# First modulation as 1-column matmuls with stationary weights, in four blocks, with h of the first two tiles made block by block

**Trace summary.** The page is one execution under the profiler, slowest core; times in us unless marked ns, Lnnn a source line. Parts: engine busy times, 40 slices in busy tenths (PEclk is TensorE's granted clock), DMA queues, the critical chain, the costliest instruction groups (busy, mean ns, idle before and its releaser), DMA issues.

```text
span 2304.6 us, 38375 instructions
## 1 busy us (share of the span) xinstructions
PE 2242.3 (97%) x14760; PEld 2007.8 (87%) x14760; DVE 1632.8 (71%) x2331; ACT 1234.9 (54%) x1729; POOL 75.0 (3%) x143
## 2 busy tenths in 40 slices
PE   3999999999999999999999999999999999999999
PEld 2888999988888888999988889899888898898888
DVE  7888777678778887677685667666756676667655
ACT  4444567564446446585554465656544555565443
POOL 0100000000000100000000000000000000000000
PEclk9999999999999999999999999999999999999999
DMA  8887465547666875655555546334555463344552
GB/s 321 298 290 270 166 226 178 199 159 282 253 239 218 284 282 187 221 189 215 192 202 198 182 160 207 147 128 166 195 186 183 150 240 140 137 165 176 190 187 104
DMA packets 79509, 467.32 MB, mean 203 GB/s; under 512 B 10080, under 2 KB 10800, under 8 KB 33168
## 3 DMA queue, kind: packets, MB, share of 16 engines
q1 hardware_dynamic: 58480, 389.12, 47.2%
q0 software_dynamic: 19312, 71.74, 8.8%
q10 hardware_dynamic: 1584, 4.62, 0.5%
HBM read 458.56 MB, written 1.05 MB: 199 GB/s over the span
## 4 chain that ended last, share of the span: by engine, by line
PE 88%; ACT 4%; DVE 4%; issue 1%; DMA 1%; ACTq 1%; DVEq 1%
PE ps L811 21%; PE ps L526 17%; PE ps L528 16%; PE ps L527 16%; PE ps L813 10%; DVE wlo L1716 2%; PE ps L640 2%; DMA adat<-in_ada 1%; PE ps L654 1%; PE ps L687 1%; ACT merged L1270 1%; DVE hx L1820 1%; ACT whi L1156 1%; PE ps L606 0%; PE ps L596 0%
## 5 line engine op out<-in xcount | busy, mean ns | idle before, releaser
L1716 DVE TENSOR_TENSOR wlo<-raw,whi 128x2048 fp32r<-128x2048 f32 x360 | 823.7, 2291 | 208.9 <-ACT whi L1156 195.2
L1156 ACT ACTIVATE whi<-raw 128x2048 fp32r<-128x2048 f32 x359 | 686.2, 1913 | 223.5 <-PE ps L528 219.4
L811 PE MATMUL ps<-hx,whi 128*128 128x512 f32 x2112 | 749.8, 399 | 5.3 <-DVE hx L1820 3.7
L813 PE MATMUL ps<-hx,wlo 128*128 128x256 f32 x2112 | 593.4, 281 | 0.0
L811 PEld LDWEIGHTS ps<-hx,whi 128*128 128x128 f32 x2112 | 397.7, 188 | 105.2 <-issue 4.7
L526 PE MATMUL ps<-hx,whi 128*128 128x256 f32 (+1 forms) x1424 | 410.8, 288 | 1.1 <-DVE wlo L1716 1.1
L527 PE MATMUL ps<-hx,whi 128*128 128x256 f32 (+1 forms) x1424 | 402.6, 283 | 0.0
L528 PE MATMUL ps<-hx,wlo 128*128 128x256 f32 (+1 forms) x1424 | 402.6, 283 | 0.0
L813 PEld LDWEIGHTS ps<-hx,wlo 128*128 128x128 f32 x2112 | 399.7, 189 | 2.1
L526 PEld LDWEIGHTS ps<-hx,whi 128*128 128x128 f32 (+1 forms) x1424 | 272.1, 191 | 7.8 <-issue 4.8
L527 PEld LDWEIGHTS ps<-hx,whi 128*128 128x128 f32 (+1 forms) x1424 | 272.4, 191 | 0.2
(11 more groups left out here) (276 smaller groups left out, 2944.5 us busy)
## 6 DMA issues: line engine op xcount, KB each, us to landing
raw<-in_w SPq DMA_DIRECT2D x360, 1024.0 KB, 4.9
adat<-in_ada POOLq DMA_DIRECT2D x128, 512.0 KB, 4.7
raw<-in_ada SPq DMA_DIRECT2D x4, 512.0 KB, 8.3
blk<-in_block POOLq DMA_DIRECT2D x2, 926.5 KB, 5.4
set_a<-set_b SPq DMA_DIRECT2D x24, 64.0 KB
x<-in_x POOLq DMA_DIRECT2D x1, 1024.0 KB, 10.2
raw<-in_ada ACTq DMA_DIRECT2D x2, 512.0 KB, 14.3
set_b<-in_ada SPq DMA_DIRECT2D x2, 512.0 KB, 12.6
```

The costliest lines, as they stand in the source:

```text
L811: mm(ps[:, bank + i, :].rearrange("p (a s) -> p a s", a=2), whi[:, slot, col:col + P], hx[:, :, k, :], start=(k == 0), stop=False)
L813: last = mm(ps[:, bank + i, 0:S], wlo[:, slot, col:col + P], hhi[:, k, :], start=False, stop=(k == KD - 1))
L1156: A(whi[:, slot, :], raw[:, slot, :], ACT.Copy).then_inc(*T.counts("hi_ready"))
L1716: tt(wlo[:, slot, :], raw[:, slot, :], whi[:, slot, :].bitcast(F32), ALU.subtract)\
```

**Timings so far.**

| | before |
|---|---|
| time, median of 3 runs | 2306.53 us (2305.97 to 2306.6) |
| profiled execution, its own time | 2306.26 us |
| its span | 2304.6 us |
| TensorE matmul busy | 2242.3 us, 97% of the span |
| VectorE busy | 1632.8 us, 71% |
| ScalarE busy | 1234.9 us, 54% |
| chain that ended last | TensorE 88%, ScalarE 4%, VectorE 4%, DMA 1% |

**Task.**

```
mod   = silu(c) @ ada_w + ada_b          # c: 1024; per sublayer 3 x 1024 values: shift, scale, gate
h     = rmsnorm(x) * norm_pre * (1 + scale) + shift
y     = (silu(h @ w_gate) * (h @ w_up)) @ w_down
x     = x + 0.5 * (1 + gate) * norm_post * rmsnorm(y)
```

**Modification.** The host stores the first 16 units in another order: block b of four units holds the weights for outputs 2b, 2b+1 (shift) and 8+2b, 9+2b (scale), each unit with 256 of the 1024 inputs on its partitions (two halves of 128 inputs by 512 outputs). TensorE multiplies each 128 x 128 piece of them as stationary operand with one column of silu(c) and adds up in PSUM, 8 products a unit. c comes in as 8 columns beside the constants (`ccol`) and gets a Silu of its own. VectorE adds the bias, applies `norm_pre` and hands on two pieces of shift and scale at a time. ScalarE and VectorE make h in four blocks of two pieces, and TensorE takes the first two weight tiles by pieces between the blocks of the modulation (`first_gate_up`). The loads are put in another order on the two queues, with the second weight tile earlier, and some use other buffers. The row squares and the Sin of the tables move to other places in the order.

```diff
@@ sync
-            sp.dma_start(cact[:, :], cin.partition_broadcast(P)).then_inc(s_c, 16)
-            for i in (0, 3):
-                sp.dma_start(first_ada[i], ada[i]).then_inc(s_first[i], 16)
-            sp.dma_start(raw[:, 0, :], w[0]).then_inc(sems["raw_full0"], 16)
-            for i in (6, 9, 12):
-                sp.dma_start(first_ada[i], ada[i]).then_inc(s_first[i], 16)
-            for i in (13, 14, 15):
-                sp.wait_ge(sems["first_used"], i - 10)
-                sp.dma_start(first_ada[i], ada[i]).then_inc(s_first[i], 16)
-            for j, used in ((1, 2), (2, 15)):
-                sp.wait_ge(sems["first_used"], used)
-                sp.dma_start(raw[:, j, :], w[j]).then_inc(sems[f"raw_full{j}"], 16)
+            first(0)
+            first(2)
+            sp.dma_start(cact[:, :], cin.partition_broadcast(P)).then_inc(s_c, 16)
+            sp.dma_start(raw[:, 0, :], w[0]).then_inc(sems["raw_full0"], 16)
+            first(5)
+            sp.dma_start(raw[:, 1, :], w[1]).then_inc(sems["raw_full1"], 16)
+            for i in (11, 12, 13, 14, 15):
+                sp.wait_ge(sems["first_used"], i - 8)
+                first(i)
+            sp.dma_start(raw[:, 2, :], w[2]).then_inc(sems["raw_full2"], 16)
@@ tensor
+            def first_units(b):
+                bank = 2 + b % 2
+                if b >= 2:
+                    pe.wait_ge(sems["first_mods"], b - 1)
+                for q in range(4):
+                    i = 4 * b + q
+                    pe.wait_ge(s_first[i], 16)
+                    for o in range(4):
+                        for j in range(2):
+                            at = CONSTS["ccol"][0] + 2 * q + j
+                            col = j * 512 + o * P
+                            last = mm(ps[:, bank, o:o + 1], first_ada[i][:, col:col + P], const[:, at:at + 1],
+                                      start=(q == 0 and j == 0 and o == 0), stop=(q == 3 and j == 1), skip_group_check=True)
+                    last.then_inc(sems["first_used"], 1)
...
+            def first_gate_up():
+                T.n["g_chunks"] += 1
+                a = tile()
+                pe.wait_ge(*T.next("h_ready", 2))
+                pieces_wide(4, a, (0, 1))
+                first_units(2)
+                pe.wait_ge(*T.next("h_ready", 2))
+                pieces_wide(4, a, (2, 3))
+                b = tile()
+                pieces_wide(6, b, (0, 1, 2, 3))
+                first_units(3)
+                pe.wait_ge(*T.next("h_ready", 2))
+                pieces_wide(4, a, (4, 5))
+                pieces_wide(6, b, (4, 5))
+                pe.wait_ge(*T.next("h_ready", 2))
+                pieces_wide(4, a, (6, 7)).then_inc(*T.counts("tile_used"))
+                pieces_wide(6, b, (6, 7)).then_inc(*T.counts("tile_used"))
+                fresh_h[0] = False
...
+            first_units(0)
             turn_rows()
+            first_units(1)
@@ scalar
-            for i in (1, 2, 4, 5, 7, 8, 10, 11):
+            for i in (1, 3, 4, 6, 7, 8, 9, 10):
                 act.dma_start(first_ada[i], ada[i]).then_inc(s_first[i], 16)
             act.wait_ge(s_pos, 32)
+            A(c("ccol"), c("ccol"), ACT.Silu).then_inc(*T.counts("c_ready"))
...
+            def first_begin():
+                act.wait_ge(*T.next("mods_ready"))
+                for b in range(4):
+                    act.wait_ge(sems["first_mods"], b + 1)
+                    pair_begin(modf[:, 0, 8:16], modf[:, 0, 0:8], b)
+                    if b == 0:
+                        act.wait_ge(sems["ang_ready"], 1)
+                        A(tables2[:, :, :], tables2[:, :, :], ACT.Sin).then_inc(sems["tab_ready"], 1)
+                        use_ln_exp()
+                    elif b == 1:
+                        act.wait_ge(sems["raw_full1"], 16)
+                        A(whi[:, 1, :], raw[:, 1, :], ACT.Copy).then_inc(sems["hi_ready"], 1)
@@ vector
+            def first_block(b):
+                v.drain()
+                v.wait_ge(sems["first_used"], 4 * b + 4)
+                bank = 2 + b % 2
+                for half in range(2):
+                    at = 2 * b + 8 * half
+                    tt(modf[:, 0, at:at + 2], ps[:, bank, 2 * half:2 * half + 2], p1(0, "ada_b", at, 2), ALU.add)
+                v.drain()
+                stt(out=modf[:, 0, at:at + 2], in0=modf[:, 0, at:at + 2], scalar=1.0, in1=p1(0, "norm_pre", 2 * b, 2),
+                    op0=ALU.add, op1=ALU.mult).then_inc(sems["first_mods"], 1)
...
-            v.wait_ge(*T.next("c_ready"))
-            for i in range(16):
-                v.wait_ge(s_first[i], 16)
-                nc.vector.tensor_tensor_reduce(first_ada[i], first_ada[i], cact[:, :], 1.0, 0.0, ALU.mult, ALU.add,
-                                               modc[:, 0, i:i + 1]).then_inc(*T.counts("first_used"))
-                if i == 3:
-                    v.wait_ge(s_x, 16)
-                    for j in range(3):
-                        v.nop().then_inc(*T.counts("x_ready"))
-                    square_last()
-                elif i == 9:
-                    split_low()
-                elif i == 11:
-                    unit_rows()
+            v.wait_ge(s_x, 16)
+            T.n["x_ready"] += 3
+            square_last()
             v.wait_ge(s_load, 16 * N_LOADS)
+            v.wait_ge(s_const, 16)
+            unit_rows()
+            split_low()
+            first_block(0)
+            v.wait_ge(*T.next("c_ready", 2))
...
-                        shift_scale(0, 0)
                         new_gain()
-                    sublayer_begin()
+                        parts((0, 1))
+                        first_block(1)
+                        parts((2, 3))
+                        split_low()
+                        first_block(2)
+                        parts((4, 5))
+                        first_block(3)
+                        parts((6, 7))
+                    else:
+                        sublayer_begin()
@@ gpsimd
+            g.wait_ge(s_x, 16)
+            g.nop().then_inc(sems["x_ready"], 3)
             g.wait_ge(sems["first_used"], 16)
```

More of the change, by code:

```diff
@@ L60 @@
 for _name, _w in [("ident", 128), ("inv1024", 128), ("negmask", 256), ("cmask", 30), ("cmask01", 30),
-                  ("invf", 1), ("rsign", 1), ("eps", 1), ("lam_init", 4)]:
+                  ("invf", 1), ("rsign", 1), ("eps", 1), ("lam_init", 4), ("ccol", 8)]:
     CONSTS[_name] = (_at, _at + _w)
@@ L271, in build @@
         names = ["raw_full0", "raw_full1", "raw_full2", "hi_ready", "lo_ready", "tile_used",
-                 "ada_full0", "ada_full1", "ada_used", "c_ready", "block1_over", "gt_ready", "first_used",
+                 "ada_full0", "ada_full1", "ada_used", "c_ready", "block1_over", "gt_ready", "first_used", "first_mods",
                  "x_ready", "sq_ready", "bank_done", "bsq_ready", "ga_rms", "gb_rms", "xsq_ready", "x_rms", "u_ready", "u1_ready", "tr_ready",
@@ L380, in build @@
         cmpl = bufB[:, 0, 0:240]
[L384 to L389, removed]
+        first_ada = [t.rearrange("p a s -> p (a s)") for t in
+                     (merged[:, 0:4, :], merged[:, 4:8, :], set_b[:, 0:4, :], set_b[:, 4:8, :], set_b[:, 8:12, :],
+                      ff[:, :, :], set_a[:, 16:20, :])]
+        first_ada += [adat[:, 0, :], adat[:, 1, :], tables[:, :, :].rearrange("p a s -> p (a s)"), blk[:, 0:D]]
+        first_ada += first_ada[2:7]
         class Instance:
@@ L419, in _, with first @@
         def _(sp):
+            def first(i):
+                sp.dma_start(first_ada[i], ada[i]).then_inc(s_first[i], 16)
+            first(0)
+            first(2)
             sp.dma_start(cact[:, :], cin.partition_broadcast(P)).then_inc(s_c, 16)
-            for i in (0, 3):
-                sp.dma_start(first_ada[i], ada[i]).then_inc(s_first[i], 16)
             sp.dma_start(raw[:, 0, :], w[0]).then_inc(sems["raw_full0"], 16)
-            for i in (6, 9, 12):
-                sp.dma_start(first_ada[i], ada[i]).then_inc(s_first[i], 16)
-            for i in (13, 14, 15):
-                sp.wait_ge(sems["first_used"], i - 10)
-                sp.dma_start(first_ada[i], ada[i]).then_inc(s_first[i], 16)
-            for j, used in ((1, 2), (2, 15)):
-                sp.wait_ge(sems["first_used"], used)
-                sp.dma_start(raw[:, j, :], w[j]).then_inc(sems[f"raw_full{j}"], 16)
+            first(5)
[4 more added lines that the diff above has]
+            sp.dma_start(raw[:, 2, :], w[2]).then_inc(sems["raw_full2"], 16)
             T = Tally(sp, sems)
@@ L840, in down, with pieces_wide, ffn @@
                 last.then_inc(*T.counts("tile_used"))
-            def ffn(gate=None):
-                gate_up()
+            def first_units(b):
[12 more added lines that the diff above has]
+                    last.then_inc(sems["first_used"], 1)
+            def pieces_wide(bank, slot, pieces):
+                for k in pieces:
+                    for i in range(2):
+                        col = k * 256 + i * P
```

(50 more changed lines are left out.)

**Effect.** The kernel now needs 1.2% more time.

| | before | after |
|---|---|---|
| time, median | 2306.57 us (4 runs: 2305.97, 2306.53 and 2306.6 us, and one that took 5648.3 us) | 2333.18 us (2331.36 to 2335.01, 4 runs) |
| ratio, 95% interval | | 1.0116 [1.0104, 1.0129] |
| span of the profiled execution | 2304.6 us | 2333.1 us |
| first matmul of the third weight tile | 57.34 us | 84.26 us |
| first matmul of the first attention scores | 275.7 us | 303.0 us |

The kernel is 26.6 us slower, and 26.9 us of shift are there when the second weight tile ends (84.26 - 57.34 us). At the first attention scores it is 27.3 us.

A forecast was written before the change was run, and what follows sets the result against it. The chain ahead of the first FFN tile was taken to run through the loads; 36.3 us, 12 pairs, units 12 to 15, 16 pairs and h end the second tile at 52.1 us, saving 5.2 us: 2301.3 us, range 2298.5 to 2305.2.

The forecast's parts named there:

- The loads would land as before: Ahead of the first FFN tile: same bytes on the same two queues, so the last units land at 34.8 us again.
- A record of such a product costs 0.06 us, a unit 0.96 us: TensorE's modulation products: priced from 32 records with 15 moving columns in 1.9 us; about twice that where TensorE is slow.
- TensorE would get fast after the first units: TensorE in the first two tiles: 12 pairs take 4.2 us at the fast pace, 6.2 us if seven or so are slow.
- most of the products would hide beneath the loads: Sixteen units ahead of and between the first tiles' pairs: 15 to 31 us on TensorE, most of it hidden beneath the loads.
- Units 8 to 11 done at 36.3 us: Third block of modulation products on TensorE: finished at 36.3 us, with the last units' loads landing at 34.8 us.
- 12 pairs: First two weight tiles, after units 8 to 11: 4.2 us at the fast pace, 6.2 us if seven or so are slow.
- units 12 to 15: Last four units of modulation products on TensorE, after the 12 pairs: 3.9 us.
- the last 16 pairs: End of the first two weight tiles on TensorE: 5.6 us, plus 0.5 us for h of the last block.
- The strongest way to the other side: Rival: TensorE stays at 0.64 us a pair, with idle gaps; second tile ends near 62 us, 2311 us; slower had 0.08.
- What is saved before the second tile ends reaches the end of the span: From its first real tile at 43.9 us TensorE is busy without a break, so the 5.2 us saved should reach the end.
- h in four blocks would shorten the path: First two tiles: pairs run between blocks, 0.5 us for h of the last block; second tile ends at 50.5 to 52.5 us.

**Why the prediction was wrong.**

It forecast 2301.3 us, 5.2 us faster, with a range of 2298.5 to 2305.2 us. The kernel takes 2333.18 us, 26.6 us more than before. In what follows a unit is 8 products of a 128x128 stationary operand with one column, in 16 records, and a pair is a matmul of 512 columns and one of 256. **The main cause is TensorE's own time for the 128 products: 46.7 us of the chain up to the end of the second weight tile, where VectorE's reductions had run mostly beside the loads.** With half of the products left out and all else kept the kernel took 2304.9 us. With all of them back on VectorE, and the new loads and blocks kept, it took 2307.37 us.

- **The loads would land as before, at about 34.8 us.** Near enough for the ScalarE queue, where the last one landed at about 32.7 us, some 20 us before TensorE came to it. Wrong for the SyncE queue, whose last unit was issued at 41.20 us, when its buffer came free. Neither mattered: TensorE waited for loads only ahead of its second unit, 0.6 us.
- **A record of such a product costs 0.06 us, a unit 0.96 us.** Wrong, and the first half of the miss. At the fast pace a record takes 0.109 us, a unit 1.74 us. The 0.06 us came from products over 64 rows that lie by turns in the lower and the upper half of the rows, with 15 moving columns. The changed kernel with 64 rows in place of 128, always the same ones, had 3.42 us a unit at the slow pace, just as with 128, and 1.85 us at the fast one. So the number of rows does not set the price. That the turns made those products cheap is the likely reading, but no run isolated it: they also wrote to two PSUM banks by turns, had 15 columns and added nothing up. What made them cheap stays open.
- **TensorE would get fast after the first units, and most of the products would hide beneath the loads.** Wrong, and the second half. In the trace TensorE was busy without a break from 17 to 60 us and stayed at 0.213 us a record, 3.41 us a unit; after the dense pairs had brought it to the fast pace at 64.0 us it fell back while still busy (granted clock 0.50, the 1.2 GHz level, from 72 to 80 us). With the roles exchanged, the column stationary and the weights moving, a unit took 1.72 us from 17 us on and the kernel 2317.28 us, although it had 7 us of extra steps.
- **"Units 8 to 11 done at 36.3 us."** They were done at 60.8 us, 24.5 us later. Then 12 pairs took 5.9 us (forecast 4.2 to 6.2), units 12 to 15 9.4 us (3.9), the last 16 pairs 8.2 us (5.6, and 0.5 for h). That puts the start of the third tile at 84.26 us in place of 52.1 us: 32.2 us, which is the miss (2333.18 - 2301.3 = 31.9 us).
- **The strongest way to the other side was the slow pace throughout, at 2311 us.** The right mechanism with about half its size, and "slower" had a chance of only 0.08: it priced a unit at 1.92 us and still let units 8 to 11 end with the loads, at 36.3 us. With 3.41 us a unit, TensorE is behind the loads from the third unit on.
- **What is saved before the second tile ends reaches the end of the span.** Right for the loss: 26.9 us at the third tile, 27.3 us at the first attention scores, 26.6 us in the medians. For a small gain it is not shown: with the products on VectorE 1.0 us was gained at the third tile, and nothing of it was left at 1506 us.
- **h in four blocks would shorten the path.** Not shown. With the products on VectorE and h made block by block the time was that of before, ratio 1.0006 [0.9996, 1.0015]. VectorE then has reductions, splits and blocks one behind another and ends the last h at 51.9 us, and TensorE, left idle between the blocks, takes the last pairs slowly.

The loss can be split from the rows: 15 units in the chain at the fast pace would be 15 x 1.74 = 26.1 us, and the slow pace adds the other 20.6 us of the 46.7 us. How much of the time a stream kept fast throughout would give back is not measured. In one execution with 64 rows the clock came up twice on the way, and the third tile began at 78.99 us, 5.3 us earlier. Adding 80 dense matmuls ahead of the stream and one ahead of each product did not keep the clock up (granted 0.50 from 20 to 31 us) and made 2357.49 us of it.

The Trainium skill ("TensorE: Matmul & The Clock Gate", Why this matters for your kernels) advises to keep TensorE busy without a break to reach its full clock. The trace of the changed kernel differs: busy without a break from 17.2 to 60.7 us, of them 6 us with transposes and dense pairs, TensorE stayed at the slow pace. With the weights moving in place of stationary it was at the fast pace from 17.1 us on, although it stood still now and then (busy 9.23 us of each 10 us).

**What to carry to other kernels.**

A matrix times one vector on TensorE with the matrix as the stationary operand is paid in weight loads, not in columns: a record with 128 stationary columns and 1 moving one took 0.109 us at the fast pace, one with 15 stationary columns and 64 moving ones, at 1427.47 us before, 0.07 us. Here that is 16 f32 records a 0.5 MB unit, 1.74 us at the fast pace and 3.41 us at the slow one, against 1.22 us on VectorE and 1.28 us for its load (0.5 MB at 410 GB/s). The clock also fell during such a stream, so price it at the slow pace; with the vector as stationary operand it stayed up. Before taking the price of a small product from a row of another stage, list in what it differs: which rows of the array its operands use and in what order, the PSUM banks, the columns, the adding up. Here the price was off by nearly half at the fast pace, and the number of rows was not the reason.

**What the runs showed of the hardware.**

- A stream of f32 products of 128x128 weights with one column, back to back, ran at 0.213 us a record from 17 to 60 us, with transposes and four dense pairs in between; after twelve dense pairs it ran at 0.109 us a record for about 4.4 us before the granted clock went to 0.50.
- With a dense matmul of 256 columns ahead of each product the clock still fell (a matmul and a product together went from 0.34 to 0.64 us). With f32 weights moving 512 columns it did not fall: 0.43 us a record from 17 us to the last unit.
- The same kind of stream was slow behind the transposes in one execution (3.41 us a unit) and fast in another (1.85 us), so the pace of such a stage is not the same in every execution.
- The granted clock in the rows says 1.00 for stretches whose pace is that of 0.50, where no change had been recorded yet: the spacing of equal instructions tells it, the column alone does not.
- f32 products over 64 rows and over 128 rows took the same time at the slow pace: 3.42 and 3.41 us for 16 records.
- The loads of dense pairs are recorded beside the product ahead of them although both use the same 128 rows: a load at 45.23 us for 0.33 us, a product at 45.23 us for 0.63 us.
